# Turning attention exponentials by a product with a diagonal of reciprocals, in place of normalising and transposing them

### Which function is being tuned?

```python
def sink_attend(q, kvs, sink):
    scores = []
    for k, v, mask in kvs:
        s = jnp.einsum('bqhgd,bkhd->bhgqk', q, k).astype(jnp.float32) * ATTN_SCALE
        if mask is not None:
            s = jnp.where(mask, s, NEG_INF)
        scores.append(s)
    s_sink = jnp.broadcast_to(sink..., scores[0].shape[:-1] + (1,))
    p = jax.nn.softmax(jnp.concatenate(scores + [s_sink], axis=-1), axis=-1)
    ...
        o = jnp.einsum('bhgqk,bkhd->bqhgd', p[..., start:start + tk].astype(v.dtype), v)
```

### What was edited?

The exponentials are no longer scaled in place. VectorE writes a 128x128 diagonal matrix of the row reciprocals (`ident` scaled row by row) to one of four slots, and TensorE multiplies each 128x128 tile of E, as the stationary operand, by that diagonal; before, it transposed the scaled tile. Both give the transposed and normalised tile.

```diff
@@ views of the scratch tile
+        SCALED = view(AT + 3072, 4, P)
         ET4, ROWM1 = view(12288, 4, 512), view(14336, CHUNK * P)
@@ TensorE, attention
                             for kt in range(u["nk"] // P):
-                                ins = pe.transpose(o[:, kt * P:(kt + 1) * P], E[:, (a0 + s) % 4, kt * P:(kt + 1) * P], ident)
+                                e = E[:, (a0 + s) % 4, kt * P:(kt + 1) * P]
+                                if kind == "odd":
+                                    ins = pe.matmul(o[:, kt * P:(kt + 1) * P], e, SCALED[:, (a0 + s) % 4, :], start=True, stop=True)
+                                else:
+                                    ins = pe.transpose(o[:, kt * P:(kt + 1) * P], e, ident)
@@ VectorE, normalise
                     link(V.reciprocal(rc[:, c], sm[:, c]))
-                    if not diff or not u["last"]:
+                    if kind == "odd":
+                        V.tensor_scalar(SCALED[:, a % 4, :], ident, rc[:, c], None, ALU.mult).then_inc(at_n, 1)
+                    elif not diff or not u["last"]:
                         V.tensor_scalar(e, e, rc[:, c], None, ALU.mult).then_inc(at_n, 1)
```

### What did one profiled run look like?

One profiled execution on the slowest core, in us unless ns is written; L12 is line 12 of the kernel. 1 busy time (PEld: TensorE's weight loads), 2 busy tenths in 40 slices (PEclk: granted clock), 3 DMA queues, 4 the chain that ended last, 5 costly groups with the idle time before them and its releaser, 6 DMA issues.

```text
span 2475.0 us, 41012 instructions
## 1 busy us (share of the span) xinstructions
PE 2381.7 (96%) x15617; PEld 1977.1 (80%) x15617; DVE 1527.2 (62%) x3424; ACT 1090.0 (44%) x2009; POOL 0.2 (0%) x4
## 2 busy tenths in 40 slices
PE   7998999999998999999999899999998999999998
PEld 3853688888884899997788899997787888778885
DVE  4567453333477776766566766856747655558893
ACT  3236343222335665543303545542304444557881
POOL 0000000000000000000000000000000000000000
PEclk9999999999999999999999999999999999999999
DMA  9237423333325666653334466543332755459997
GB/s 336 90 118 256 154 85 94 102 92 96 94 86 186 206 186 188 193 177 90 93 100 130 151 196 194 167 127 96 107 85 70 256 190 174 141 204 354 333 357 269
DMA packets 182499, 409.85 MB, mean 166 GB/s; under 512 B 20256, under 2 KB 20512, under 8 KB 181792
## 3 DMA queue, kind: packets, MB, share of 16 engines
q1 hardware_dynamic: 182304, 407.23, 50.4%
HBM read 406.10 MB, written 1.05 MB: 165 GB/s over the span
## 4 chain that ended last, share of the span: by engine, by line
PE 88%; DVE 8%; ACT 1%; issue 1%; DMA 1%; SPq 0%; DVEq 0%; ACTq 0%
PE bank L853 11%; PE bank L856 11%; PE bank L857 11%; PE bank L1167 9%; PE bank L1184 6%; PE bank L1187 5%; PE bank L1188 5%; PE bank L815 5%; PE bank L873 2%; PE bank L876 2%; PE bank L877 2%; PE bank L1008 2%; PE bank L1094 2%; PE bank L1142 2%; PE bank L1319 1%
## 5 line engine op out<-in xcount | busy, mean ns | idle before, releaser
L2525 DVE TENSOR_TENSOR WL<-ring,WH 128x512 fp32r<-128x512 f32 x632 | 413.4, 686 | 228.5 <-ACT WH L1746 226.8
L1746 ACT ACTIVATE WH<-ring 128x512 fp32r<-128x512 f32 x632 | 375.9, 625 | 286.4 <-PE bank L853 196.6
L2610 DVE TENSOR_TENSOR WLE<-slots,WHE 128x1024 fp32r<-128x1024 f32 x231 | 281.2, 1223 | 123.0 <-ACT WHE L1746 119.9
L1746 ACT ACTIVATE WHE<-slots 128x1024 fp32r<-128x1024 f32 x231 | 244.7, 1061 | 115.0 <-PE bank L1184 113.7
L853 PE MATMUL bank<-AH,WH 128*128 128x256 f32 (+1 forms) x832 | 266.0, 320 | 10.1 <-DVE WL L2525 4.6
L856 PE MATMUL bank<-AL,WH 128*128 128x256 f32 (+1 forms) x832 | 265.4, 319 | 0.0
L857 PE MATMUL bank<-AH,WL 128*128 128x256 f32 (+1 forms) x832 | 263.7, 317 | 0.0
L1167 PE MATMUL bank<-X,ring 128*128 128x256 f32 x1024 | 249.4, 391 | 0.0
L1167 PEld LDWEIGHTS bank<-X,ring 128*128 128x128 f32 x1024 | 189.4, 191 | 35.6 <-issue 7.3
L853 PEld LDWEIGHTS bank<-AH,WH 128*128 128x128 f32 x832 | 157.8, 190 | 24.5 <-DVE WL L2525 5.0
L857 PEld LDWEIGHTS bank<-AH,WL 128*128 128x128 f32 x832 | 157.7, 190 | 12.1
(11 more groups left out here) (419 smaller groups left out, 4790.5 us busy)
## 6 DMA issues: line engine op xcount, KB each, us to landing
ring<-stream SPq DMA_DIRECT2D x992, 256.0 KB, 2.8
slots<-experts SPq DMA_DIRECT2D x264, 512.0 KB, 5.3
con<-consts SPq DMA_DIRECT2D x1, 2884.0 KB, 13.1
X<-xin SPq DMA_DIRECT2D x1, 2048.0 KB, 10.3
par<-params SPq DMA_DIRECT2D x1, 1302.5 KB, 6.7
LAST<-final_rows SPq DMA_DIRECT2D x1, 1024.0 KB, 4.9
out<-ZO SPq DMA_DIRECT2D x4, 256.0 KB, 2.0
con<-consts SPq DMA_DIRECT2D x1, 132.0 KB, 2.7
```

What stands on the lines that cost most here:

```text
L1746: return nc.scalar.activation(o, i, fn, **kw)
L2525: V.tensor_tensor(WL[:, s % SPLIT, :], ring[:, c % RING, :], WH[:, s % SPLIT, :].bitcast(F32), ALU.subtract).then_inc(w_taken, 1)
L2610: V.tensor_tensor(WLE[:, s % PAIR_SPLIT, :], pair(pair_of(s)), WHE[:, s % PAIR_SPLIT, :].bitcast(F32), ALU.subtract).then_inc(pair_taken, 1)
```

### How fast was the old version?

| | before |
|---|---|
| timed executions | 2484.52 us median (2483.64, 2484.52, 2503.65) |
| profiled execution: span from first to last instruction (the page gives no other time of it) | 2475.0 us |
| mean granted TensorE clock | 0.988 of full speed |
| TensorE products busy | 2381.7 us, 96% |
| TensorE weight loads busy | 1977.1 us, 80% |
| VectorE busy | 1527.2 us, 62% |
| ScalarE busy | 1090.0 us, 44% |
| chain that ended last | TensorE 88%, VectorE 8% |

### What did the forecast say?

TensorE was taken to bound the second attention of the first type: its period would go from 4.56 to 4.82 us, +0.26 us in each of 16 pairs, +4 us on 2484.5. Forecast 2488.5 us, range 2483 to 2496.

### What happened to the run time?

New time over old: 1.003, so close to no change.

| | before | after |
|---|---|---|
| median of 20 executions each | 2487.5 us | 2495.81 us |
| ratio after to before, 95% interval | | 1.003 [1.0017, 1.0043] |
| profiled execution: time / span | not given / 2475.0 us | 2490.34 / 2488.6 us |
| first instruction to the first scores of the attention | 748.39 us | 754.85 us |
| the attention: first scores to the first products after it | 75.27 us | 82.84 us |

What follows compares the result with a forecast made beforehand.

Steps and rivals of the forecast that it cites:

- VectorE's share: In the second attention of the first type, scaling 128 columns instead of 512 takes about 0.2 us from each unit.
- that this gains nothing together with the products: In that attention's period, the 0.34 us wait for VectorE goes; TensorE's longer work more than eats VectorE's gain, +0.26 us a pair.
- the release of the second four tiles: VectorE's normalisation ahead of each period's second four tiles would come 0.2 us earlier, 0.72 us after the first tiles begin.
- the products' time: On TensorE in that attention, four tiles as two-instruction fp32 products take 8 x 0.11 = 0.88 us instead of 0.58.
- the ends of the loop: The attention's loop was counted as 16 equal pairs, each +0.26 us, +4 us in all.
- The rival: In that attention, unhidden 190 ns weight loads: 16 take 3.0 us a pair, +1.5 us a pair, 2509 us; chance 0.04.

### Why was the prediction right?

**Main cause.** The loop of this attention went from a path through VectorE and TensorE, 4.56 us a pair of units with a wait of 0.34 us, to one that TensorE fills alone, 5.04 us a pair. An fp32 product with the diagonal is two instructions where a transpose is one. With the products alone put in and VectorE's wide scaling kept, the attention took 83.72 us against 75.27 before and 82.84 with the whole change; with the products made one instruction each, it took 72.14. The attention's +7.57 us accounts for the measured +0.3% [0.17%, 0.43%], which is 8.3 us between the medians.

**Partly luck: the time itself.** The forecast added 4 us to 2484.5 and gave 2483 to 2496 us. The measured 2495.81 lies 0.2 us inside the upper end. The rise was about twice the forecast one, and the kernel before, with 20 executions in place of 3, stands at 2487.5 instead of 2484.52. That the change stays far below 1% is not luck: the interval ends at 0.43%.

**Right: VectorE's share.** The forecast took 0.2 us a unit from the scaling, by the 128-column form of the same line. It measured 286 ns against 486 (the 512-column form in this attention), and with the narrow scaling alone the period fell by just that, to 4.36 us.

**Right in the main: that this gains nothing together with the products.** The forecast set the release of the second four tiles (0.72 us after the first begin) against the length of the first four products (0.88) and concluded that the wait goes and TensorE sets the period. In the profile after, the sixteen products run as one group with no wait in it. With the narrow scaling alone the second four tiles did start 0.72 us after the first, and the attention fell by 3.2 us, to 72.06; beside the products the same scaling is worth 0.9 us (83.72 - 82.84).

**Mis-sized: the products' time.** This is the main error of size. The forecast gave the eight instructions of four tiles 8 x 0.11 = 0.88 us, 1.76 a period; the sixteen took 1.98, so that the period grew by 0.48 us and not by 0.26. The spacing was right, but it is the spacing inside a group, while the transposes that were taken out had been counted from a group's start to the next line's start, with the cost of changing lines in it. In the profile after, the sixteen last 2.05 us, the last of them 0.275, so fifteen steps take 1.775 us; at 0.1115 (the 32 instructions before the first attention) they would take 1.67. The 0.10 us more is lost at the group's first step: its first instruction is recorded with 377 ns, the others with 275. From the last product's start to the next line's start pass another 1.98 - 1.775 = 0.205 us, 0.09 more than a step. Together that is the missing 0.2 us a period. The transposes carry such a loss twice in the forecast's sum: two groups of 0.58 us make 1.16, eight in an unbroken row take 1.03. So TensorE's own work in the kernel before was 4.09 us a period and not 4.22. The line that gives the spacing, from the timeline of the kernel after:

```profile
156.77 3.73 PE L816 MATMUL bank<-par,S 128*128 128x128 f32 x32
```

(3.73 - 0.275) / 31 = 0.1115 us.

**Nearly right: the ends of the loop.** The forecast took the same gain for each of 16 pairs. 16 x 0.48 would be 7.7 us, and the attention grew by 7.57, since the departures nearly cancel. Between the third and the sixteenth scores the loop took 65.35 us against 59.31, +6.04 in 13 periods. One of them gained only 0.30: it has no weight products, and there TensorE still waits for VectorE, 0.53 us.

```profile
794.28 1.16 PE L1130 MATMUL bank<-S 128*128 128x128 f32 x8 [0.53 <-DVE S L2455]
```

The last stretch, from the sixteenth scores to the end of the attention, holds the tiles of two pairs and grew by 1.43 us (11.05 against 9.62): an ordinary period's 0.48, and 0.95 for the last eight tiles, which follow with no wait in either kernel, so that no wait pays for the longer products. The second period gained only 0.11.

**The rival did not come.** The forecast's way to over 1% slower was that the 190 ns weight loads would not hide behind products of 128 columns, 3.0 us a pair. The loads do last 192 ns, but they overlap one another and the products. Sixteen of them, 3.07 us one after the other, took 1.86 us, beside products that took 1.98 to the next line:

```profile
763.32 1.86 PEld L1130 LDWEIGHTS bank<-S 128*128 128x128 f32 x16 [0.86 <-issue]
```

The page "FP8 and Floating Point Precision" of the Trainium skill, section "TensorE Precision Notes", says that a true fp32 product makes four passes through the array. Four passes of 128 columns at 2.4 GHz would be 0.21 us, an estimate by that page. The traces agree as far as they go: they show no passes, but the fp32 product stands in them as two instructions, 0.22 us together.

### What carries over to other kernels?

A product with a diagonal can replace scaling and transposing for the price of a transpose only if it is one instruction on TensorE; in fp32 it is two, and a loop in which TensorE waits for little has no room for the second. Before work is moved to the engine that is nearly full, add up that engine's work without its waits (here 4.09 of 4.56 us, with the eight transposes taken in an unbroken row, 1.03 us) and see whether the new sum passes the period (here 5.04). When a group of instructions is replaced by a longer one, take both in the same measure, from its first start to the next line's first start, since the spacing inside a group leaves out the change from line to line.

### What did the runs show of the hardware?

One instruction with a new 128-column stationary tile takes TensorE 0.11 us in a group, whether it is a transpose, a reduced-precision product or half of an fp32 product. Groups with no wait inside show it: eight transposes last 1.09 us, the first of them 329 ns, so the other seven add 0.109 each; eight reduced-precision products 1.11 us, the first 328 ns, 0.112 each; sixteen halves of fp32 products 2.05 us, the first 377 ns, 0.112 each. The forecast had counted 0.58 / 4 = 0.145 us for a transpose. The page "TensorE: Matmul & The Clock Gate" of the Trainium skill, section "LDWEIGHTS (loading the stationary operand)", gives a load, in ns, its columns divided by 1.2, an estimate of 107 ns for 128 columns. The spacing of 0.11 us agrees with it; the loads' own records, 140 ns for transposes and 192 ns for the products, are longer and overlap. Whether the load or the product sets the spacing is open; no run here tells them apart.

The part ahead of the attention, the same in all five traces, took from 748.39 to 754.85 us, at a mean granted clock of 0.97 or 0.98. So the two profiled spans alone would have put the change at 13.6 us, where the medians differ by 8.3.
